# The low parts of all weights move from GpSimd and VectorE to VectorE alone

## The edit

The list of GpSimd's pieces is empty, and VectorE's holds every piece of the layer. Nothing else in the program is edited, so `ahead` and `split_to` on VectorE now take every piece in order, and GpSimd's `low_parts` does nothing.

```diff
-BY_POOL = [i for i, (_n, _, _) in enumerate(PIECES)
-           if _n.startswith("mg") or _n in [f"g{_k}.1" for _k in range(11, 16)] + ["gu1_0.0", "wo0.0", "wo1.0"]]
+BY_POOL = []
 BY_DVE = [i for i in range(len(PIECES)) if i not in BY_POOL]
```

## The program it belongs to

```python
def hybrid_mixer(hn, ...):                        # hn: (1, 256, 1024)
    proj = hn @ w_in
    ...                                           # the four branches, 256 wide each
    branches = jnp.stack([out_a, out_b, out_c, out_d], axis=2)
    gates = jax.nn.sigmoid(gate_logits.reshape(bsz, s, N_BRANCH, D_MODEL))
    merged = jnp.sum(gates * jnp.einsum("bsnc,ncd->bsnd", branches, w_branch), axis=2)
    return merged @ w_out

for l in range(DEPTH):                            # DEPTH = 2
    x = x + 0.5 * swiglu(rms_norm(x, ffn1_norm[l]), ...)
    x = x + hybrid_mixer(rms_norm(x, mix_norm[l]), ...)
    x = x + 0.5 * swiglu(rms_norm(x, ffn2_norm[l]), ...)
return rms_norm(x, final_norm)
```

## Where the time went without the edit

| engine | busy us | share of the span | instructions |
|---|---|---|---|
| TensorE (PE) | 1339.0 | 97% | 11102 |
| VectorE (DVE) | 919.4 | 66% | 1359 |
| ScalarE (ACT) | 651.9 | 47% | 942 |
| GpSimd (POOL) | 259.8 | 19% | 199 |
| low parts on VectorE, line 1235 | 475.1 | | 382, of 1273 ns mean |
| low parts on GpSimd, line 1144 | 79.2 | | 32, of 2483 ns mean |

### Profiler output for the unedited kernel

The page is one execution under the profiler, slowest core; times in us unless marked ns, Lnnn a source line. Parts: engine busy times, 40 slices in busy tenths (PEclk is TensorE's granted clock), DMA queues, the critical chain, the costliest instruction groups (busy, mean ns, idle before and its releaser), DMA issues.

```text
span 1385.7 us, 26198 instructions
## 1 busy us (share of the span) xinstructions
PE 1339.0 (97%) x11102; PEld 1306.5 (94%) x11102; DVE 919.4 (66%) x1359; ACT 651.9 (47%) x942; POOL 259.8 (19%) x199
## 2 busy tenths in 40 slices
PE   6999999999999999999999999999899999999998
PEld 6999999988898999999999999999888999999997
DVE  6777546876976865555477765577678677655553
ACT  6444547633234454444454455476322354544442
POOL 2000011005742720000110000200168254100000
PEclk9999999989999999999999999999999999999999
DMA  6555554533232545556555556454322335455553
GB/s 228 192 183 188 191 189 148 182 98 114 64 108 76 183 142 192 187 193 216 185 164 185 183 186 198 150 182 151 116 84 78 106 117 174 154 189 192 190 178 118
DMA packets 61316, 220.17 MB, mean 159 GB/s; under 512 B 6928, under 2 KB 7184, under 8 KB 60688
## 3 DMA queue, kind: packets, MB, share of 16 engines
q1 hardware_dynamic: 61200, 218.50, 49.0%
HBM read 217.42 MB, written 1.05 MB: 158 GB/s over the span
## 4 chain that ended last, share of the span: by engine, by line
PE 79%; DVE 15%; ACT 3%; DMA 1%; issue 1%; SPq 0%; DVEq 0%; ACTq 0%
PE bank L479 24%; PE bank L480 23%; PE bank L481 23%; DVE wlo L1235 4%; PE bank L728 2%; ACT whi L890 1%; DMA raw<-weights 1%; PE bank L499 1%; DVE qkv L1450 1%; DVE bank L1573 1%; PE bank L716 1%; DVE tmpA L1572 1%; PE bank L657 1%; DVE flat L1255 1%; PE bank L668 1%
## 5 line engine op out<-in xcount | busy, mean ns | idle before, releaser
L479 PE MATMUL bank<-xh,whi 128*128 128x256 f32 x2384 | 677.3, 284 | 5.7 <-DVE wlo L1235 4.5
L480 PE MATMUL bank<-xl,whi 128*128 128x256 f32 x2384 | 669.5, 281 | 0.0
L481 PE MATMUL bank<-xh,wlo 128*128 128x256 f32 x2384 | 668.3, 280 | 0.0
L1235 DVE TENSOR_TENSOR wlo<-raw,whi 128x1024 fp32r<-128x1024 f32 (+1 forms) x382 | 475.1, 1273 | 158.6 <-ACT whi L890 157.0
L890 ACT ACTIVATE whi<-raw 128x1024 fp32r<-128x1024 f32 (+1 forms) x414 | 417.0, 1035 | 106.7 <-DMA raw<-weights 89.2
L479 PEld LDWEIGHTS bank<-xh,whi 128*128 128x128 f32 x2384 | 451.9, 190 | 13.7 <-issue 8.1
L480 PEld LDWEIGHTS bank<-xl,whi 128*128 128x128 f32 x2384 | 452.0, 190 | 0.2
L481 PEld LDWEIGHTS bank<-xh,wlo 128*128 128x128 f32 x2384 | 451.7, 189 | 0.0
L479 PE MATMUL bank<-hh,whi 128*128 128x256 f32 x704 | 197.3, 280 | 0.0
L480 PE MATMUL bank<-hl,whi 128*128 128x256 f32 x704 | 196.8, 280 | 0.0
L481 PE MATMUL bank<-hh,wlo 128*128 128x256 f32 x704 | 196.5, 279 | 0.0
(11 more groups left out here) (347 smaller groups left out, 1357.3 us busy)
## 6 DMA issues: line engine op xcount, KB each, us to landing
raw<-weights SPq DMA_DIRECT2D x350, 512.0 KB, 3.9
raw<-weights SPq DMA_DIRECT2D x64, 448.0 KB, 3.9
cst<-consts SPq DMA_DIRECT2D x1, 1088.0 KB, 11.8
par<-params SPq DMA_DIRECT2D x1, 1072.5 KB, 8.2
par<-params SPq DMA_DIRECT2D x1, 1060.5 KB, 9.7
x<-x_in SPq DMA_DIRECT2D x1, 1024.0 KB, 5.6
y_out<-ret SPq DMA_DIRECT2D x4, 256.0 KB, 2.2
ropec<-positions SPq DMA_DIRECT2D x1, 128.0 KB, 2.1
```

The lines of the kernel that those rows point to most:

```text
L479: mm(out, w[0], a[0], start=start, stop=False)
L480: mm(out, w[0], a[1], start=False, stop=False)
L481: return mm(out, w[1], a[0], start=False, stop=stop)
L1235: V.tensor_tensor(slot(wlo, i), slot(raw, i), r32(slot(whi, i)), ALU.subtract).then_inc(S("low_dve"), 1)
```

## Expected

The prediction took TensorE to bound the kernel (1339.0 of 1385.7 us busy). It added 2.8 us for each layer, 5.6 for both, and about 0.7 at the start: 6.3 us more, with 1393.5 us predicted, range 1388.5 to 1399.

## Timing with the edit

New time over old: 1.0045, so close to no change.

The kernel takes 1392.13 us (median of 20 runs; 1385.95 us for the kernel before, also in 20): a ratio of 1.0045, 95% interval 1.0032 to 1.0059, or 6.2 us more. One of the 20 runs of the kernel before took 1465.57 us, in a second, slower state that the ratio leaves out.

The account below looks back on a forecast made before the run.

Parts of the forecast that it names:

- VectorE's round becomes 4.0 us.: Merge: one low part of about 1.17 us in each of eight rounds makes VectorE's 2.83 us per output tile 4.0 us.
- The end of the collision: Last branch: without GpSimd's low parts VectorE's chain gets some 4 us shorter and hands over about 3 us earlier.
- TensorE begins the merge at about the same time.: Merge start: mg0 and mg1 (2.3 us) now follow the last branch on VectorE, offsetting its handover about 3 us earlier.
- Where TensorE pays: First output units: they end 0.7 us after the last sum, at 491.2 instead of about 488.2, 3 us later.
- the 2.8 us per layer: Each layer's loss: 3 us at the first output units, plus 0.4 for wo0.1, less 0.6 of shorter late-gate waits.
- the forecast's own path: Merge to first output units: last sum moves from about 484.5 to 490.5; TensorE's filler, ended at 482.56, had left slack.
- The small terms: wo0.1 queued behind the last sum, 0.4 us; shorter late-gate waits, less 0.6; the program's first low part, about 0.7.
- The sum: Whole kernel: 2.8 us for each layer, 5.6 for both, plus about 0.7 at the program's start: 6.3 us, 0.45%.
- The strongest other side: Merge entered 4 us sooner, cancelling the longer rounds, about 1384 us; no separate chance given (within 0.3%: 0.28).

## Looking back

### Why the prediction was right

The forecast was 1393.5 us; measured were 1392.13 us, 0.45% more than before (interval 0.32% to 0.59%). The main cause of the loss: VectorE was already full in the merge, and one low part in each of the eight rounds makes a round 3.79 us instead of 2.83, longer than the 2.8 us of products that TensorE has for it (24 of 0.117 us). TensorE then waits for banks that VectorE has not emptied, 2.3 us in the first layer and 2.4 in the second. The part of the second layer from the triangular solve to the first sum into x (late gates, merge, first output units) took 91.59 us instead of 88.43. With two additions of the merge left out, rounds of 3.00 us, all low parts still on VectorE, the bank waits vanished, that part took 87.95 us, and the kernel took 1385.85 us, a ratio of 0.998 (0.9966 to 0.9995) to the kernel before (1388.01 us beside it).

- **"VectorE's round becomes 4.0 us."** Right in kind, 0.2 too long: 3.79 us. A low part adds 1.14 us from start to start, and the round lost the short gap between its last addition and the next operation.
- **The end of the collision.** The forecast had VectorE's operations in the last branch short again without GpSimd's low parts beside them. Right. Before, a VectorE low part next to one of GpSimd's took 3.33 us and a copy 2.52; after, two low parts took 2.35 together and the copy 0.43. From its first late reciprocal to the handover of the last branch VectorE needed 17.55 us before (440.97 to 458.52, first layer) and 14.34 after (435.90 to 450.24): 3.2 us less, where I had said about 3.
- **"TensorE begins the merge at about the same time."** Right: counted from the last subtraction of the triangular solve in the second layer, the first merge product started after 53.62 us before (1082.55 to 1136.17) and 53.51 after (1080.63 to 1134.14). The 1.0 us wait for the low part of g15.0 turned into one of 1.5 us for that of mg0, which VectorE makes only behind the last branch. This order has a share in the loss: with mg0's low part one place earlier on VectorE the part named above took 90.23 us, 1.36 less, and the kernel 1390.66 us, ratio 1.0014 (0.9996 to 1.0032).
- **Where TensorE pays.** Here the reasoning was wrong and the sum nearly right. I let TensorE keep its pace through the merge, take its filler at the old place and then wait for the last sums. In fact it waited inside the merge and ahead of the filler, 0.4, 0.7 and 1.3 us, because the kernel has four banks for these products and TensorE can run only so far ahead; the first output units then ran from 1163.05 to about 1168.9 without a wait for a sum, the last of which was done at about 1167.9. Both limits end within a few tenths of each other in this kernel, so the 2.8 us per layer came out close to the measured 3.16. That is luck in part: the last sum came 5.3 us later (counted from the triangular solve in the second layer), not 6, and with 5.3 the forecast's own path gives only 2.1 us.
- **The small terms.** For wo0.1 0.4 us was expected and 0.16 measured; TensorE's wait for the second state update in the late gates shrank from 1.3 to 0.8 us, where 0.6 us of shorter waits were expected. The program's first low part, expected at 0.7 us, cost about 1.1: the first gate activation of the first half SwiGLU started at 29.41 us instead of 28.18, and 0.15 us of that had been lost ahead of it.
- **The sum.** The forecast took both layers as equal. In the traces the second lost 3.16 us and the first only 1.5: in the first layer of the kernel before the granted clock fell to 0.68 for 4 us behind a wait in the late gates, and the part named above took 89.97 us instead of 88.43, while after the change the clock did not fall there; the forecast had no term for that. With the 1.1 us at the start this makes 5.8 us, the runs 6.2 with an interval from about 4.4 to 8.2. Whether all of the start's 1.1 us reaches the end is not settled, nor how many of the runs have that fall of the clock.
- **The strongest other side**, that the end of the collision would bring the merge 4 us forward and cancel the rounds, did not come: mg0 and mg1 stood behind the last branch on VectorE, as the forecast said. That the collision is dear was seen most plainly with only the late gates' low parts moved: 1394.78 us, ratio 1.0047, because GpSimd's low parts of mg0 to mg3 then fell on the last branch and stretched its last four steps from 2.7 to 9.6 us. With only the merge's low parts moved the kernel took 1398.94 us, ratio 1.0079.

### What to carry to other kernels

Before work moves to an engine that looks two thirds busy, look at its round in the stage that gets the work: if it has no idle time there, every added microsecond is a longer round, and the bottleneck engine waits for its buffers even though its own work has not changed. A move between GpSimd and VectorE has two sides, the work and the collisions; half of the move can cost as much as the whole, because it shifts when the rest of GpSimd's work falls on VectorE. Here GpSimd's low parts were cheap beside the merge, whose VectorE operations read a bank, and dear beside the branches, whose operations read two tiles in SBUF.

### What the runs showed of the hardware

With the late gates' low parts alone on VectorE, GpSimd's subtractions (2.4 to 2.6 us each) ran beside the last branch. VectorE's operations with both inputs in SBUF stretched from 0.69 to 1.50 and 2.71 us, a cast within SBUF from 0.43 to 2.46. The reciprocal, with one input, kept its 3.34 to 3.35 us, in the kernel before too, where GpSimd worked beside all of it (reciprocal from 1130.27 to 1133.61, GpSimd from 1129.22 to 1133.86); and in the merge of the kernel before the operations with one input in a bank took 0.41 to 0.70 us, the same as after, when GpSimd had nothing to do. GpSimd's two pairs of subtractions ended at 1133.56 and 1138.93 us, the VectorE operations that stood beside them at 1134.24 and 1139.48. The Trainium skill, "SBUF — State Buffer", section "Who interferes with whom", states that a VectorE instruction with two SBUF inputs contends with a GpSimd instruction that reads SBUF, that copies and casts can contend when they run in a mode that uses both of VectorE's port pairs, and that an instruction with at most one SBUF input outside those modes does not; the traces agree in all these cases.

A fall of the clock can follow a stall. The same kernel's windows of all engines after TensorE's wait of 5.1 us (length, then busy time and instructions of each engine, granted clock, DMA share, GB/s):

```profile
1140.00:1144.00 4.00, 4.00 (x24) 4.00 (x23) 1.28 (x3) 1.06 (x1) 1.64 (x1) 0.62 0.36 123
1144.00:1150.00 6.00, 6.00 (x53) 6.00 (x52) 4.85 (x12) 1.42 (x3) 2.58 (x2) 1.00 0.30 87
```

For these 4 us the granted clock was 0.62, most of them at the lower of the two levels (1.2 GHz), and products started 0.21 us apart instead of 0.12; with the whole change, whose waits were 0.2 to 1.5 us long, the granted clock was 1.00 from 1075 to 1180 us. The fall to 0.68 in the first layer of the kernel before followed a wait of 1.3 us; its second layer has the same wait, and the clock stayed at 1.00 there. What decides between the two stays open.
